# Retention pass of a two-layer diffusion backbone: output epilogue delayed by a tile, gate computed with Exp and Ln

## The chip, the cores and the metric

One Trainium2 chip, all 8 cores, each with one element of the batch and the same program. The metric is the device time of the slowest core in microseconds. The profile is that of the slowest core of one profiled execution.

## The reference

Two layers over 2048 latent tokens and 256 context tokens of width 1024. Each layer modulates and normalises its input, projects it, mixes tokens in three ways (retention, latent attention, pooling), projects the result back and adds it to the stream; then comes an MLP with squared ReLU. The change concerns the end of the retention branch, four heads of 64:

```python
def head_norm(o):
    of = o.astype(jnp.float32)
    mu = jnp.mean(of, axis=-1, keepdims=True)
    var = jnp.mean(jnp.square(of - mu), axis=-1, keepdims=True)
    return (of - mu) * lax.rsqrt(var + EPS)

def retention_out(o, g):
    B, L = o.shape[:2]
    return jax.nn.silu(g) * head_norm(o).reshape(B, L, RET_W).astype(g.dtype)
```

where `o` is the sum of a forward and a backward retention, computed in chunks of 128 tokens with a running state, and `g` is one of the projected column groups. `ret_l` goes, with the other two branches, through `w_out` into the residual.

## The kernel before

The stream `X` stays in SBUF as [128, 8, 2304] f32, features on partitions, and the modulated input `H` beside it in bf16. Tokens come in 18 tiles of 128 (`tb`) and 5 blocks (`BLK`): block 0 is the context (256 tokens, tiles 0 and 1), blocks 1 to 4 have 512 tokens (four tiles each). In layer 1 the context has no output, so 34 tiles in all have one.

Every instruction is recorded by a helper (`MM` line 370, `TR` 374, `ACT` 382, `TT` 385, `TS` 389, `STT` 394, `RSUM` 403, `RECIP` 406), so the profile's lines are those of helpers. An engine executes its list strictly in the order in which the helpers were called; the helper `_record` adds a semaphore wait where a buffer or a PSUM bank was last written or read elsewhere. For a PSUM bank also a read waits for a read by another engine. There is no scheduler: the order of the calls is the order of the work.

PSUM has banks 0 to 6 (`gen_banks`) and `psT` for transposes. `next_bank(list)` hands out the banks of a list in turn, by one counter for the whole program.

The retention pass of a layer runs first backwards (`p2A`, `p2B`, states only, kept in `snapB`) and then forwards, in the part that the diff touches. `p3A(tb)` (line 647) projects a tile: 16 matmuls of 512 columns with `Wret`, into two banks, `qk` (queries and keys) and `vg` (values and gate). VectorE rotates `qk` into `krf` (through `t1f`, `t2f`) and scales the keys into `kdt`; ScalarE casts the values into `vbt` and `krf` into `qkb`. `p3B(tb)` (line 670) transposes `qkb` into `psT`; ScalarE copies `qT` and `kT`, VectorE makes `qfT` and `qbT`; scores go to the bank `stb`, masked into `SD`; twelve small matmuls make the output in the bank `ob`, four the state's increment in `ub`; VectorE updates `Sst` and ScalarE casts it to `Sbf`. Then, in the same function, the epilogue: the head norm on VectorE and ScalarE (`st4`, `cen`, `sqf`), the gate `gtf` (lines 721 to 725: Exp on ScalarE; add, reciprocal and multiply on VectorE), their product `rout`, two transposes of it into `psT`, a copy into `mixr`. After the last tile of a block the output projection follows: for each of eight chunks of 128 output features two matmuls with `Wout_r` into a bank and `xupdate` (line 502), one VectorE instruction that adds the gated result to `X`. The banks of `stb`, `ob`, `ub` and of the output projection come from `next_bank([4, 5, 6])`.

The loop at lines 742 to 746 calls `p3A(tb + 1)` and then `p3B(tb)`. Buffers with two copies are chosen by `tb % 2`.

Of the kernel before, what the change touches and what calls it, by code (L numbers as in the profile page):

```python
# [239 lines left out]
def build_nc(stage=None):  # L240
# [272 lines left out]
    try:  # L513
      for l in range(2):
# [121 lines left out]
          SD = [ar.alloc("SD", [128, 4, 128], BF16) for _ in range(2)]  # L636
          st4 = [ar.alloc("st4", [128, 16], F32) for _ in range(2)]
          cen = [ar.alloc("cen", [128, 256], F32) for _ in range(2)]
          sqf = [ar.alloc("sqf", [128, 256], F32) for _ in range(2)]
          gtf = [ar.alloc("gtf", [128, 256], F32) for _ in range(2)]  # L640
          rout = [ar.alloc("rout", [128, 256], BF16) for _ in range(2)]
          mixr = [ar.alloc("mixr", [128, 2, 512], BF16) for _ in range(2)]
          MEMSET(Sst[:, :], 0.0, ["Sst"], eng="dve")
          MEMSET(Sbf[:, :], 0.0, ["Sbf"], eng="dve")
          p3 = {}

          def p3A(tb):
# [12 lines left out]
              if want_out:  # L660
                  rope_tok(qk.ap(0, 128, 0, 512), qk.key, tb, krf[i2][:, 0:512], ("krf", i2), i2, 8)
              else:
                  rope_tok(qk.ap(0, 128, 256, 512), qk.key, tb, krf[i2][:, 256:512], ("krf", i2), i2, 4)
              TT(kdt[i2][:, :].rearrange("p (h d) -> p h d", h=4), krf[i2][:, 256:512].rearrange("p (h d) -> p h d", h=4),
                 bc(wk[:, 0, :], 2, [128, 4, 64]), ALU.mult, [("krf", i2), "wk"], [("kdt", i2)])
              CP(vbt[i2][:, :], vg.ap(0, 128, 0, 256), [vg.key], [("vbt", i2)], eng="act")
              if want_out:
                  CP(qkb[i2][:, :], krf[i2][:, :], [("krf", i2)], [("qkb", i2)], eng="act")

          def p3B(tb):  # L670
              i2 = tb % 2
              bi = 0 if tb < 2 else 1 + (tb - 2) // 4
              t0b, nb = BLK[bi]
              want_out = bi in qblocks
              qk, vg = p3.pop(tb)
              if want_out:
                  for h in range(4):
                      TR(psT[0:64, h * 128:(h + 1) * 128], qkb[i2][:, h * 64:(h + 1) * 64], [("qkb", i2)], ["psT"])
                      TR(psT[0:64, (4 + h) * 128:(5 + h) * 128], qkb[i2][:, 256 + h * 64:256 + (h + 1) * 64], [("qkb", i2)], ["psT"])
                  pq = psT[0:64, 0:512].rearrange("p (h i) -> p h i", h=4)  # L680
                  pk = psT[0:64, 512:1024].rearrange("p (h i) -> p h i", h=4)
                  CP(qT[i2][:, :, :], pq, ["psT"], [("qT", i2)], eng="act")
                  CP(kT[i2][:, :, :], pk, ["psT"], [("kT", i2)], eng="act")
                  TT(qfT[i2][:, :, :], pq, tabQ[0:64, 0, :, :], ALU.mult, ["psT", "tabQ"], [("qfT", i2)])
                  TT(qbT[i2][:, :, :], pq, tabQ[0:64, 1, :, :], ALU.mult, ["psT", "tabQ"], [("qbT", i2)])
                  stb = next_bank([4, 5, 6])
                  for h in range(4):
                      MM(stb.ap(0, 128, h * 128, (h + 1) * 128), kT[i2][:, h, :], qT[i2][:, h, :], True, True,
                         [("kT", i2), ("qT", i2)], [stb.key])
                  TT(SD[i2][:, :, :], stb.ap(0, 128, 0, 512).rearrange("p (h i) -> p h i", h=4), Mtab[:, :, :], ALU.mult,  # L690
                     [stb.key, "Mtab"], [("SD", i2)])
                  ob = next_bank([4, 5, 6])
                  for h in range(4):
                      oc_ = ob.ap(0, 128, h * 64, (h + 1) * 64)
                      MM(oc_, qfT[i2][:, h, :], Sbf[:, h * 64:(h + 1) * 64], True, False, [("qfT", i2), "Sbf"], [ob.key])
                      MM(oc_, qbT[i2][:, h, :], snapB[:, tb, h * 64:(h + 1) * 64], False, False,
                         [("qbT", i2), ("snapB", tb)], [ob.key])
                      MM(oc_, SD[i2][:, h, :], vbt[i2][:, h * 64:(h + 1) * 64], False, True,
                         [("SD", i2), ("vbt", i2)], [ob.key])
              ub = next_bank([4, 5, 6])  # L700
              for h in range(4):
                  MM(ub.ap(0, 64, h * 64, h * 64 + 64), kdt[i2][:, h * 64:(h + 1) * 64], vbt[i2][:, h * 64:(h + 1) * 64],
                     True, True, [("kdt", i2), ("vbt", i2)], [ub.key])
              TT(Sst[:, :].rearrange("p (h d) -> p h d", h=4), Sst[:, :].rearrange("p (h d) -> p h d", h=4),
                 bc(G[0:64, 0, :], 2, [64, 4, 64]), ALU.mult, ["Sst", "G"], ["Sst"])
              TT(Sst[:, :], Sst[:, :], ub.ap(0, 64, 0, 256), ALU.add, ["Sst", ub.key], ["Sst"])
              CP(Sbf[:, :], Sst[:, :], ["Sst"], ["Sbf"], eng="act")
              if not want_out:
                  return
              s4_ = st4[i2]  # L710
              sk4 = ("st4", i2)
              o3 = ob.ap(0, 128, 0, 256).rearrange("p (h d) -> p h d", h=4)
              RSUM(s4_[:, 0:4], o3, [ob.key], [sk4])
              TS(s4_[:, 0:4], s4_[:, 0:4], -1.0 / 64.0, None, ALU.mult, None, [sk4], [sk4])
              c3 = cen[i2][:, :].rearrange("p (h d) -> p h d", h=4)
              TT(c3, o3, bc(s4_[:, 0:4], 2, [128, 4, 64]), ALU.add, [ob.key, sk4], [("cen", i2)])
              TT(sqf[i2][:, :], cen[i2][:, :], cen[i2][:, :], ALU.mult, [("cen", i2)], [("sqf", i2)])
              RSUM(s4_[:, 4:8], sqf[i2][:, :].rearrange("p (h d) -> p h d", h=4), [("sqf", i2)], [sk4])
              ACT(s4_[:, 4:8], s4_[:, 4:8], AF.Ln, [sk4, "epsb"], [sk4], bias=epsb[:, 1:2], scale=1.0 / 64.0)
# [537 lines left out]
```

How the kernel before makes its waits and increments, by code:

```python
            def run(ename, e):  # L164
                for o in self.ops[ename]:
                    for k, v in o.waits.items():
                        if k in ENGS:
                            e.wait_ge(sems[k], counts[k][v])
                        else:
                            e.wait_ge(sems[k], v)
                    if o.fn is None:
                        continue
                    ins = o.fn(e)
                    if o.dma_sem is not None:
                        ins.then_inc(sems[o.dma_sem], 16)
                    elif o.milestone:
                        ins.then_inc(sems[ename], 1)
```

## Time and profile before

| | us |
|---|---|
| two timed runs | 3874.9 and 4148.4, median 4011.7 |
| profiled execution | 3868.9 |
| its span, slowest core | 3867.4 |
| spans of the 8 cores | 3846.8 to 3867.4 |
| TensorE matmul busy | 2750.9 (71%) |
| VectorE busy | 1788.1 (46%) |
| ScalarE busy | 1287.6 (33%) |
| mean granted clock of the cores | 0.808 to 0.817 |

PE is TensorE's matmuls, PEld its weight loads, DVE is VectorE, ACT is ScalarE, SP and POOL issue the transfers. The granted clock is given as a share of TensorE's full speed. A row of a timeline is an instruction, or several alike that follow each other (x16); what stands in brackets is how long the engine was idle before it and which instruction on which engine ended that.

### The profile page before, as it was taken

The page shows a single profiled execution, that of the slowest core. Times are in us where ns is not written, and L with a number is a line of the kernel's source. Part 1 is how long each engine was busy: PE and PEld are TensorE (multiplying, and loading weights), DVE is VectorE, ACT ScalarE, POOL GpSimd, SP SyncE. Part 2 cuts the span into 40 slices and gives each one's busy share as a digit, 9 for nine tenths or more (in the row PEclk, how much of TensorE's full clock was granted, in tenths as well). Part 3 has the DMA queues.
Part 4 walks back from the last instruction along what each step waited for, and adds up shares of the span by engine and source line. Part 5 has one row for each costly group of instructions (what it writes and reads, how often), then busy time and mean ns, then how long its engine had stood idle before and what let it go on. Part 6 is the DMA issues. An engine that isn't in the chain of part 4 may idle for free.

```text
span 3867.4 us, 38961 instructions; the slowest of 8 cores (3846.8 to 3867.4 us)
## 1 busy us (share of the span) xinstructions
PE 2750.9 (71%) x12912; PEld 1201.5 (31%) x12912; DVE 1788.1 (46%) x2987; ACT 1287.6 (33%) x1863; POOL 54.2 (1%) x78
## 2 busy tenths in 40 slices
PE   1164446779979956999993644477798897599996
PEld 0122223333323312444441222243333332244442
DVE  1265553253353324555553655533534442455555
ACT  2321111037646652111115211111565575311112
POOL 0000000000000000000000000000000000000000
PEclk9586666578868968999996866666888797799998
DMA  8500001110000006333000100011100000321202
GB/s 186 86 1 0 1 0 19 33 23 1 1 1 1 1 1 109 67 65 52 15 1 2 42 1 1 1 19 33 22 1 1 1 1 1 66 44 28 39 1 87
DMA packets 58465, 101.21 MB, mean 26 GB/s; under 512 B 5792, under 2 KB 26528, under 8 KB 56992
## 3 DMA queue, kind: packets, MB, share of 16 engines
q0 software_dynamic: 49696, 73.73, 11.7%
q1 hardware_dynamic: 8576, 25.00, 2.0%
q8 instruction: 110, 1.80, 0.2%
q14 instruction: 83, 0.68, 0.1%
HBM read 164.06 MB, written 8.39 MB: 45 GB/s over the span
## 4 chain that ended last, share of the span: by engine, by line
PE 59%; DVE 14%; ACT 13%; issue 6%; DMA 5%; SPq 1%; DVEq 0%; ACTq 0%; POOL 0%; POOLq 0%
PE ps L370 55%; ACT PT L382 4%; PE psT L370 3%; ACT H L382 2%; ACT sq L382 2%; DVE gtf L406 2%; ACT rden L382 1%; DVE h L385 1%; DVE tmpf L394 1%; ACT rl L382 1%; DVE kTm L400 1%; DMA Wret<-w_in_ext 1%; SPq L119 1%; DVE t2f L385 1%; DVE Sst L385 1%
## 5 line engine op out<-in xcount | busy, mean ns | idle before, releaser
L394 DVE SCALAR_TENSOR_TENSOR X<-ps,modT,X 128x512 f32<-128x512 f32 (+1 forms) x790 | 564.1, 722 | 385.1 <-PE ps L370 333.6
L382 ACT ACTIVATE PT<-ps 128x1024 bf16<-128x1024 f32 (+1 forms) x584 | 565.2, 1016 | 273.9 <-PE ps L370 272.8
L370 PE MATMUL ps<-h,W 128*128 128x512 bf16 (+1 forms) x2304 | 494.3, 367 | 77.7 <-DVE h L385 77.7
L370 PE MATMUL ps<-H,W 128*128 128x512 bf16 (+1 forms) x2304 | 486.2, 370 | 45.1 <-DMA W<-w_ff 45.1
L382 ACT ACTIVATE rl<-ps 128x512 f32<-128x512 f32 (+1 forms) x288 | 165.2, 574 | 891.7 <-PE ps L370 885.0
L370 PE MATMUL ps<-qTh,kTm 96*128 96x512 bf16 (+1 forms) x1168 | 382.2, 414 | 40.7 <-ACT PT L382 40.7
L370 PE MATMUL ps<-PT,vaug 128*65 128x512 bf16 (+1 forms) x1168 | 377.3, 408 | 6.4 <-DVE mixh L385 4.8
L385 DVE TENSOR_TENSOR h<-rl 128x512 bf16<-128x512 f32 (+1 forms) x288 | 190.8, 663 | 369.5 <-ACT rl L382 369.5
L370 PEld LDWEIGHTS ps<-h,W 128*128 128x128 bf16 x2304 | 220.1, 98 | 340.3 <-issue 111.0
L370 PEld LDWEIGHTS ps<-H,W 128*128 128x128 bf16 x2304 | 226.4, 99 | 292.2 <-issue 49.9
L370 PE MATMUL ps<-Wret,H 128*128 128x512 bf16 x864 | 251.5, 453 | 51.3 <-DMA Wret<-w_in_ext 51.3
L370 PE MATMUL ps<-sq,ones 128*128 128x512 bf16 (+1 forms) x184 | 75.5, 590 | 222.1 <-ACT sq L382 222.1
L374 PE MATMUL psT<-ident,rout 128*128 128x128 bf16 x68 | 12.6, 288 | 255.3 <-DVE rout L385 255.3
L394 DVE SCALAR_TENSOR_TENSOR tmpf<-X,A,rs 128x512 f32<-128x512 f32 (+1 forms) x152 | 106.0, 709 | 185.8 <-ACT rs L382 169.0
L370 PEld LDWEIGHTS ps<-PT,vaug 128*65 128x65 bf16 x1168 | 138.4, 119 | 161.4 <-issue 49.7
L370 PEld LDWEIGHTS ps<-qTh,kTm 96*128 96x128 bf16 x1168 | 94.1, 102 | 284.4 <-issue 244.1
L370 PEld LDWEIGHTS ps<-Wret,H 128*128 128x128 bf16 x864 | 95.0, 115 | 181.3 <-issue 122.7
L394 DVE SCALAR_TENSOR_TENSOR X<-psT,modT,X 128x512 f32<-128x512 f32 (+1 forms) x74 | 52.9, 715 | 197.0 <-PE psT L370 197.0
L382 ACT ACTIVATE vbt<-ps 128x256 bf16<-128x256 f32 x72 | 27.6, 383 | 289.8 <-PE ps L370 199.8
L370 PE MATMUL ps<-mixp,Wout_p 64*128 64x512 bf16 (+1 forms) x288 | 116.1, 596 | 9.0 <-DVE mixp L385 9.0
L382 ACT ACTIVATE H<-tmpf,modT 128x512 bf16<-128x512 f32 (+1 forms) x152 | 104.6, 688 | 36.1 <-DVE tmpf L394 27.1
L370 PEld LDWEIGHTS ps<-sq,ones 128*128 128x128 bf16 x184 | 23.7, 138 | 272.7 <-issue 271.5
(146 smaller groups left out, 2630.8 us busy)
## 6 DMA issues: line engine op xcount, KB each, us to landing
W<-w_ff POOLq DMA_DIRECT2D x32, 1024.0 KB, 18.3
wada<-w_ada POOLq DMA_DIRECT2D x12, 2048.0 KB, 22.2
X<-xT SPq DMA_DIRECT2D x8, 1152.0 KB, 24.4
outT<-ost SPq DMA_DIRECT2D x32, 256.0 KB, 2.7
Wret<-w_in_ext POOLq DMA_DIRECT2D x2, 2048.0 KB, 19.4
ropeM<-ropeM SPq DMA_DIRECT2D x2, 2048.0 KB, 8.9
Wout_m<-w_out POOLq DMA_DIRECT2D x2, 1024.0 KB, 12.5
Wm<-w_in_ext POOLq DMA_DIRECT2D x2, 832.0 KB, 12.3
```

Source lines behind the costliest of these rows:

```text
L119: return e.dma_start(out=out, in_=in_)
L370: fw.op("pe", lambda e: e.matmul(out, lhsT, rhs, start=start, stop=stop), r, w)
L374: fw.op("pe", lambda e: e.transpose(out, in_, ident[0:p, 0:p]), list(r) + ["ident"], w)
L382: fw.op("act", lambda e: e.activation(out=out, in_=in_, func=func, **kw), r, w)
L385: fw.op(eng, lambda e: e.tensor_tensor(out=out, in0=in0, in1=in1, op=op), r, w)
L394: fw.op(eng, lambda e: e.scalar_tensor_tensor(out=out, in0=in0, scalar=scalar, in1=in1, op0=op0, op1=op1), r, w)
L400: fw.op(eng, lambda e: e.tensor_copy(out=out, in_=in_), r, w)
L406: fw.op("dve", lambda e: e.reciprocal(out=out, in_=in_), r, w)
```

## The change

The epilogue becomes a function `p3C`, called a tile later: the loop now calls `p3A(tb + 1)`, `p3B(tb)`, `p3C(tb - 1)`, and `p3C(17)` once at the end. The gate moves into `p3A`, and is computed as exp(-ln(1 + exp(-g))) by three ScalarE instructions; add and reciprocal on VectorE go. `gtf` has three copies, `sqf` goes and its place is taken by `mtmp`. The scores and the state's increment take bank 4, `ob` alternates between banks 5 and 6, and the output projection takes `next_bank([4])`.

```diff
+                  i3 = tb % 3
+                  gk = ("gtf", i3)
+                  ACT(gtf[i3][:, :], vg.ap(0, 128, 256, 512), AF.Exp, [vg.key], [gk], scale=-1.0)
+                  ACT(gtf[i3][:, :], gtf[i3][:, :], AF.Ln, [gk, "epsb"], [gk], bias=epsb[:, 2:3])
+                  ACT(gtf[i3][:, :], gtf[i3][:, :], AF.Exp, [gk], [gk], scale=-1.0)
+                  TT(gtf[i3][:, :], vg.ap(0, 128, 256, 512), gtf[i3][:, :], ALU.mult, [vg.key, gk], [gk])
 
           def p3B(tb):
...
-                  stb = next_bank([4, 5, 6])
+                  stb = Bank(*gen_banks[4])
...
-                  ob = next_bank([4, 5, 6])
+                  ob = Bank(*gen_banks[5 + (tb % 2)])
+                  p3o[tb] = ob
...
-              ub = next_bank([4, 5, 6])
+              ub = Bank(*gen_banks[4])
...
-              if not want_out:
+
+          def p3C(tb):
...
-              TT(sqf[i2][:, :], cen[i2][:, :], cen[i2][:, :], ALU.mult, [("cen", i2)], [("sqf", i2)])
-              RSUM(s4_[:, 4:8], sqf[i2][:, :].rearrange("p (h d) -> p h d", h=4), [("sqf", i2)], [sk4])
+              sq1 = mtmp[:, :, :].rearrange("p a i -> p (a i)")
+              TT(sq1, cen[i2][:, :], cen[i2][:, :], ALU.mult, [("cen", i2)], ["sqf1"])
+              RSUM(s4_[:, 4:8], sq1.rearrange("p (h d) -> p h d", h=4), ["sqf1"], [sk4])
               ACT(s4_[:, 4:8], s4_[:, 4:8], AF.Ln, [sk4, "epsb"], [sk4], bias=epsb[:, 1:2], scale=1.0 / 64.0)
               ACT(s4_[:, 4:8], s4_[:, 4:8], AF.Exp, [sk4], [sk4], scale=-0.5)
-              gk = ("gtf", i2)
-              ACT(gtf[i2][:, :], vg.ap(0, 128, 256, 512), AF.Exp, [vg.key], [gk], scale=-1.0)
-              TS(gtf[i2][:, :], gtf[i2][:, :], 1.0, None, ALU.add, None, [gk], [gk])
-              RECIP(gtf[i2][:, :], gtf[i2][:, :], [gk], [gk])
-              TT(gtf[i2][:, :], vg.ap(0, 128, 256, 512), gtf[i2][:, :], ALU.mult, [vg.key, gk], [gk])
...
-                      bank = next_bank([4, 5, 6])
+                      bank = next_bank([4])
...
               p3B(tb)
+              if tb >= 1:
+                  p3C(tb - 1)
+          p3C(NT - 1)
```

Three places show how the order of instructions changes. First ScalarE's list for one tile in the middle of layer 0, before; names are buffers, with the number of their allocation (`gtf_116` and `gtf_117` are the two copies of the gate, `ps_0` and `ps_1` are PSUM):

```order
L382 ACTIVATE vbt_96<-ps_0 128x256
L382 ACTIVATE qkb_98<-krf_88 128x512
L382 ACTIVATE qT_101<-psT 64x512
L382 ACTIVATE kT_103<-psT 64x512
L382 ACTIVATE Sbf_87<-Sst_86 64x256
L382 ACTIVATE st_69_111<-st_69_111,epsb_65 128x4
L382 ACTIVATE st_69_111<-st_69_111 128x4
L382 ACTIVATE gtf_117<-ps_1 128x256
L382 ACTIVATE mixr_121<-psT 128x2x128
```

and the same place with the change:

```order
L382 ACTIVATE vbt_96<-ps_0 128x256
L382 ACTIVATE qkb_98<-krf_88 128x512
L382 ACTIVATE gtf_114<-ps_0 128x256
L382 ACTIVATE gtf_114<-gtf_114,epsb_65 128x256
L382 ACTIVATE gtf_114<-gtf_114 128x256
L382 ACTIVATE qT_101<-psT 64x512
L382 ACTIVATE kT_103<-psT 64x512
L382 ACTIVATE Sbf_87<-Sst_86 64x256
L382 ACTIVATE st_68_110<-st_68_110,epsb_65 128x4
L382 ACTIVATE st_68_110<-st_68_110 128x4
L382 ACTIVATE mixr_120<-psT 128x2x128
```

The gate's one instruction behind the norm became three ahead of the copies `qT` and `kT`, and the norm's statistics are those of the other copy, of the tile before.

Second, VectorE's epilogue of a tile, from the state update to the next tile's rotation, before:

```order
L385 TENSOR_TENSOR Sst_86<-Sst_86,ps_0 64x256
L403 TENSOR_REDUCE st_68_110<-ps_2 128x4
L389 TENSOR_SCALAR st_68_110<-st_68_110 128x4
L385 TENSOR_TENSOR cen_112<-ps_2,st_68_110 128x256
L385 TENSOR_TENSOR sqf_114<-cen_112 128x256
L403 TENSOR_REDUCE st_68_110<-sqf_114 128x4
L389 TENSOR_SCALAR gtf_116<-gtf_116 128x256
L406 RECIPROCAL gtf_116<-gtf_116 128x256
L385 TENSOR_TENSOR gtf_116<-ps_0,gtf_116 128x256
L385 TENSOR_TENSOR cen_112<-cen_112,st_68_110 128x256
L385 TENSOR_TENSOR rout_118<-cen_112,gtf_116 128x256
L385 TENSOR_TENSOR t1f_90<-ps_0,cosD_76 128x512
```

and with the change:

```order
L385 TENSOR_TENSOR Sst_86<-Sst_86,ps_0 64x256
L403 TENSOR_REDUCE st_69_111<-ps_2 128x4
L389 TENSOR_SCALAR st_69_111<-st_69_111 128x4
L385 TENSOR_TENSOR cen_113<-ps_2,st_69_111 128x256
L385 TENSOR_TENSOR mtmp_81<-cen_113 128x256
L403 TENSOR_REDUCE st_69_111<-mtmp_81 128x4
L385 TENSOR_TENSOR cen_113<-cen_113,st_69_111 128x256
L385 TENSOR_TENSOR rout_118<-cen_113,gtf_114 128x256
L385 TENSOR_TENSOR t1f_90<-ps_0,cosD_76 128x512
```

Three gate instructions are gone from it, and it keeps its place between the state update and the next rotation.

Third, TensorE's output projection of a 512-token block, before (`ps_0`, `ps_1`, `ps_2` are banks 4, 5 and 6 here):

```order
L370 MATMUL ps_1<-mixr_121,Wout_r_75 128x512 x2
L370 MATMUL ps_2<-mixr_121,Wout_r_75 128x512 x2
L370 MATMUL ps_0<-mixr_121,Wout_r_75 128x512 x2
L370 MATMUL ps_1<-mixr_121,Wout_r_75 128x512 x2
L370 MATMUL ps_2<-mixr_121,Wout_r_75 128x512 x2
L370 MATMUL ps_0<-mixr_121,Wout_r_75 128x512 x2
L370 MATMUL ps_1<-mixr_121,Wout_r_75 128x512 x2
L370 MATMUL ps_2<-mixr_121,Wout_r_75 128x512 x2
```

and with the change, with what stands around it:

```order
L370 MATMUL ps_1<-vbt_96,SD_108 128x64
L370 MATMUL ps_0<-vbt_96,kdt_94 64x64 x4
L374 MATMUL psT<-ident_45,rout_118 128x128 x2
L370 MATMUL ps_0<-mixr_120,Wout_r_75 128x512 x16
L370 MATMUL ps_0<-Wret_74,H_44 128x512 x16
```

All sixteen write bank 4, and they still stand between the transposes of `rout` and the next projection.

## Rows read from the trace of the kernel before

**Rows 1.** The page's 40 equal slices: TensorE's busy share and granted clock, in tenths.
```profile
PE   1164446779979956999993644477798897599996
PEclk9586666578868968999996866666888797799998
```

**Rows 2.** Window 244 to 607: us, then PE, PEld, DVE, ACT, POOL busy, clock, DMA.
```profile
244.00:607.00 363.00, 169.99 (x898) 79.49 (x899) 203.32 (x393) 63.66 (x163) 0.00 (x0) 0.67 0.00 1
```

**Rows 3.** Groups: forms xcount | busy us, mean ns | idle before, releasers.
```profile
L394 DVE SCALAR_TENSOR_TENSOR X<-ps,modT,X 128x512 f32<-128x512 f32 x704 | 525.6, 751 | 354.0 <-PE ps L370 302.6
...
L406 DVE RECIPROCAL gtf<-gtf 128x256 f32<-128x256 f32 x34 | 59.6, 1753 | 3.9 <-DVE gtf L389 0.5
...
L374 PE MATMUL psT<-ident,rout 128*128 128x128 bf16 x68 | 12.6, 288 | 255.3 <-DVE rout L385 255.3
...
L382 ACT ACTIVATE gtf<-ps 128x256 f32<-128x256 f32 x34 | 12.4, 366 | 0.0
...
L382 ACT ACTIVATE rs<-ps,epsb 128x256 f32<-128x256 f32 x3 | 1.4, 475 | 6.3 <-PE ps L370 6.3
...
L382 ACT ACT_TABLE_LOAD x1 | 1.3, 1283 | 47.4 <-DMA cc<-cc 47.4
...
L382 ACT ACTIVATE rs<-rs 128x256 f32<-128x256 f32 x3 | 1.2, 416 | 0.3
```

**Rows 4.** Timeline of one tile, ScalarE and VectorE: start us, duration us, engine, what.
```profile
435.91 0.63 ACT L382 ACTIVATE qkb<-krf 128x512 bf16<-128x512 f32 x1 [0.34 <-DVE krf L385]
...
436.44 0.57 ACT L382 ACTIVATE qT<-psT 64x512 bf16<-64x512 bf16 x1
...
437.60 0.68 DVE L385 TENSOR_TENSOR qfT<-psT,tabQ 64x512 bf16<-64x512 bf16 x1 [1.25 <-ACT kT L382]
...
444.13 0.30 ACT L382 ACTIVATE st<-st,epsb 128x4 f32<-128x4 f32 x1 [1.77 <-DVE st L403]
...
444.51 0.20 ACT L382 ACTIVATE st<-st 128x4 f32<-128x4 f32 x1
...
447.69 0.41 DVE L385 TENSOR_TENSOR cen<-cen,st 128x256 f32<-128x256 f32 x1
...
448.21 0.42 DVE L385 TENSOR_TENSOR rout<-cen,gtf 128x256 bf16<-128x256 f32 x1
```

**Rows 5.** Timeline around the output projections of block 0 and of a block of 512.
```profile
287.37 3.65 PE L370 MATMUL ps<-mixr,Wout_r 128*128 128x256 bf16 x16 [0.62 <-ACT mixr L382]
...
288.06 3.55 DVE L394 SCALAR_TENSOR_TENSOR X<-ps,modT,X 128x256 f32<-128x256 f32 x8 [1.83 <-PE ps L370]
...
449.77 5.82 PE L370 MATMUL ps<-mixr,Wout_r 128*128 128x512 bf16 x16 [0.62 <-ACT mixr L382]
...
450.89 5.94 DVE L394 SCALAR_TENSOR_TENSOR X<-ps,modT,X 128x512 f32<-128x512 f32 x8 [2.25 <-PE ps L370]
...
455.44 3.62 PE L370 MATMUL ps<-Wret,H 128*128 128x512 bf16 x16
```

**Rows 6.** Timeline, TensorE: the pairs of `rout` transposes of four tiles.
```profile
410.17 0.37 PE L374 MATMUL psT<-ident,rout 128*128 128x128 bf16 x2 [7.46 <-DVE rout L385]
...
429.92 0.37 PE L374 MATMUL psT<-ident,rout 128*128 128x128 bf16 x2 [7.46 <-DVE rout L385]
...
448.78 0.37 PE L374 MATMUL psT<-ident,rout 128*128 128x128 bf16 x2 [7.46 <-DVE rout L385]
...
472.78 0.37 PE L374 MATMUL psT<-ident,rout 128*128 128x128 bf16 x2 [7.46 <-DVE rout L385]
```

**Rows 7.** Windows of 1 us, columns as in rows 2.
```profile
415.00:416.00 1.00, 1.00 (x4) 0.39 (x3) 0.79 (x3) 0.00 (x0) 0.00 (x0) 0.60 0.00 0
419.00:420.00 1.00, 0.35 (x4) 0.10 (x1) 1.00 (x3) 0.00 (x0) 0.00 (x0) 0.61 0.00 0
432.00:433.00 1.00, 1.00 (x5) 0.33 (x3) 0.00 (x0) 0.00 (x0) 0.00 (x0) 0.56 0.00 0
453.00:454.00 1.00, 1.00 (x5) 0.34 (x3) 0.90 (x2) 0.00 (x0) 0.00 (x0) 0.82 0.00 0
```

More of the change, by code:

```diff
@@ L638, in build_nc @@
           cen = [ar.alloc("cen", [128, 256], F32) for _ in range(2)]
-          sqf = [ar.alloc("sqf", [128, 256], F32) for _ in range(2)]
-          gtf = [ar.alloc("gtf", [128, 256], F32) for _ in range(2)]
+          gtf = [ar.alloc("gtf", [128, 256], F32) for _ in range(3)]
           rout = [ar.alloc("rout", [128, 256], BF16) for _ in range(2)]
@@ L645, in build_nc @@
           p3 = {}
+          p3o = {}
           def p3A(tb):
@@ L674, in p3B @@
               want_out = bi in qblocks
-              qk, vg = p3.pop(tb)
+              p3.pop(tb)
               if want_out:
@@ L707, in p3B @@
               CP(Sbf[:, :], Sst[:, :], ["Sst"], ["Sbf"], eng="act")
-              if not want_out:
+          def p3C(tb):
+              i2 = tb % 2
+              bi = 0 if tb < 2 else 1 + (tb - 2) // 4
+              t0b, nb = BLK[bi]
+              if bi not in qblocks:
                   return
+              ob = p3o.pop(tb)
               s4_ = st4[i2]
@@ L716, in p3B @@
               TT(c3, o3, bc(s4_[:, 0:4], 2, [128, 4, 64]), ALU.add, [ob.key, sk4], [("cen", i2)])
-              TT(sqf[i2][:, :], cen[i2][:, :], cen[i2][:, :], ALU.mult, [("cen", i2)], [("sqf", i2)])
-              RSUM(s4_[:, 4:8], sqf[i2][:, :].rearrange("p (h d) -> p h d", h=4), [("sqf", i2)], [sk4])
+              sq1 = mtmp[:, :, :].rearrange("p a i -> p (a i)")
+              TT(sq1, cen[i2][:, :], cen[i2][:, :], ALU.mult, [("cen", i2)], ["sqf1"])
+              RSUM(s4_[:, 4:8], sq1.rearrange("p (h d) -> p h d", h=4), ["sqf1"], [sk4])
               ACT(s4_[:, 4:8], s4_[:, 4:8], AF.Ln, [sk4, "epsb"], [sk4], bias=epsb[:, 1:2], scale=1.0 / 64.0)
               ACT(s4_[:, 4:8], s4_[:, 4:8], AF.Exp, [sk4], [sk4], scale=-0.5)
-              gk = ("gtf", i2)
-              ACT(gtf[i2][:, :], vg.ap(0, 128, 256, 512), AF.Exp, [vg.key], [gk], scale=-1.0)
-              TS(gtf[i2][:, :], gtf[i2][:, :], 1.0, None, ALU.add, None, [gk], [gk])
-              RECIP(gtf[i2][:, :], gtf[i2][:, :], [gk], [gk])
-              TT(gtf[i2][:, :], vg.ap(0, 128, 256, 512), gtf[i2][:, :], ALU.mult, [vg.key, gk], [gk])
+              i3 = tb % 3
+              gk = ("gtf", i3)
               TT(c3, c3, bc(s4_[:, 4:8], 2, [128, 4, 64]), ALU.mult, [("cen", i2), sk4], [("cen", i2)])
-              TT(rout[i2][:, :], cen[i2][:, :], gtf[i2][:, :], ALU.mult, [("cen", i2), gk], [("rout", i2)])
+              TT(rout[i2][:, :], cen[i2][:, :], gtf[i3][:, :], ALU.mult, [("cen", i2), gk], [("rout", i2)])
               mb = mixr[bi % 2]
```

## The prediction

> **What bounds the kernel now.** I read the page's slices first. TensorE is the busiest engine, but in slices 4 to 6 and 24 to 26 its digit falls to 4 and its granted clock to 6 [rows 1]. These slices hold the retention pass that the diff touches, once in each layer. In the first of them (244 to 607 us) TensorE is busy 170 of 363 us, VectorE 203, ScalarE 64 [rows 2]: nobody is full, so the pass is a chain of waits. The groups say which: the transposes of `rout` find TensorE idle for 255.3 us in all, 34 pairs and about 7.5 us each, released by VectorE's `rout` [rows 3]. The rest of the kernel is not touched (only the turn of the bank counter differs after the pass, by a multiple of every list length except those of 5, 6 and 7 banks; I price that at nothing).
>
> The timeline of one tile gives the chain. After the bursts of projection matmuls for tile tb+1, ScalarE casts `qkb` (435.91) and then copies `qT` and `kT`; VectorE multiplies `qfT` (437.60), and so on to the output `ob` and the state; then head norm, gate, `rout` (448.21), and only then TensorE's transposes of `rout` and the next projection [rows 4, 6]. From one pair of `rout` transposes to the next it takes 19.75 or 18.86 us [rows 6]; twenty such periods in both layers average 19.06. Where the output projection stands between two pairs it takes 24.00 [rows 6], five of them average 24.05. So a 512-token output projection costs 5.0 us of the chain.
>
> **The change, part by part.** There are 34 tiles with an output (18 in layer 0, 16 in layer 1) and 9 output projections: block 0 with 256 tokens once, and 512 tokens eight times.
>
> 1. *Delaying the epilogue (p3C) by a tile.* In the program order of every engine p3C(tb-1) stands right behind p3B(tb), where p3C(tb) stood. VectorE runs in order, and the head norm of tile tb-1 starts after the state update of tile tb, as the head norm of tile tb did. The `rout` transposes stay behind p3B's matmuls and ahead of the next projection, so TensorE waits for VectorE's whole norm as before. The delay itself earns nothing: 0 us. It only changes which tile is normalised.
>
> 2. *Gate out of the epilogue.* The second small activation of `st` ends at 444.51 + 0.20 = 444.71; the normalising multiply starts only at 447.69, since the gate's add, the reciprocal (1753 ns [rows 3]) and the multiply stand ahead of it. Without them it starts about 0.11 after the activation, as `qfT` stands behind `kT`, at 444.82. `rout` follows 0.52 later: 445.34 for 448.21 [rows 4]. That is 2.87 us a tile, all of it on the chain: 34 x 2.87 = 97.6 us. What is late next is the norm itself, for it is serial.
>
> 3. *Gate into p3A.* ScalarE now runs Exp, Ln, Exp on 128x256 between `qkb` and `qT`, each needing the one before. Exp from PSUM costs 366 ns. Exp from SBUF costs 416, as the row `rs<-rs` of that shape. No row has Ln with a bias from SBUF; `rs<-ps,epsb` is Ln with a bias at that size from PSUM, 475 [rows 3]. The least it can be is 366, the most is 475 with the 50 ns that separate 416 from 366: 525. A dependent activation starts 0.08 after the end of the one before (444.13 + 0.30 to 444.51), an independent one 0.10 before that end (`qT` at 436.44 against 435.91 + 0.63) [rows 4]. So `qT` is later by 0.37 + 0.08 + 0.50 + 0.08 + 0.42 - 0.10 = 1.35 us (1.2 to 1.4), and `qfT` after `kT` with it. All of it is on the chain, since ScalarE is waited for there: 34 x 1.35 = 45.9 us. If it were hidden entirely the term would be 0; I see nothing that hides it. The gate's multiply on VectorE (0.43) starts about 0.1 after the last Exp and is over about 0.5 before `kT` is, so it costs nothing; without that cover it would be 14 us in all. The page "ScalarE: Activation LUTs" of the Trainium skill (What happens when an `exp` ACTIVATE runs) says that every function takes 0.833 ns for each element of a lane; by that alone the three would cost 0.64 us and the sum would be some 24 us lower. Rows 3 speak against it: such an instruction of 256 elements takes 366 ns and more here, because of a fixed part that a dependent chain pays each time.
>
> 4. *One bank for the output projection.* This is the part that costs. Before, the eight pairs of matmuls took three banks in turn and ran ahead of VectorE: first matmul at 449.77, the next projection at 455.44, so 5.67 us [rows 5]. `next_bank([4])` makes the second pair wait until VectorE has read the first. One turn is: first matmul to the start of the X update, 450.89 - 449.77 = 1.12 at the low clock [rows 5]; the update, 0.75 [rows 3]; release to the next matmul, 0.14 (`rout` ends at 448.64, its transpose starts at 448.78 [rows 4, 6]). Together 2.01. Until the next projection can start: 7 x 2.01 + 0.85 (the last pair, two at 0.427) = 14.9 us for 5.67. Moreover the projection behind it now starts at the low clock, where today the output projection had warmed it up (453.2, the window's mean 0.82 [rows 7]). So I count from the period: the first output matmul comes 0.83 later after the transposes than a projection would, so the step is 0.83 + 14.9 = 15.7 where it was 5.0: 10.7 us more, for 6 projections, 64.2 us. Two groups end the pass and have nothing behind them: 7 x 2.01 + 1.12 + 0.75 = 15.9, where it was 450.89 + 5.94 - 449.77 = 7.1: 8.8 each, 17.6. Block 0: a turn is 288.06 - 287.37 = 0.69, 0.48 for the update (eight take 3.55 us, overlapping a little) and 0.14, so 1.31; 7 x 1.31 + 0.43 = 9.6 for 3.5, and some 0.4 for the colder burst: 6.5. In sum 88.3 us. The lower end is a warm ping-pong, below.
>
> 5. *Banks of the rest.* Scores and state share bank 4: the state's matmuls already wait for `SD` through the output matmuls. `ob` alternates between 5 and 6, and its reader is a tile behind: no wait. The squares in `mtmp` replace a buffer of the same size: 0.
>
> Sum against the profiled execution's own time, 3868.9 (span 3867.4): 3868.9 - 97.6 + 45.9 + 88.3 = 3905.5, so **3905 us**. The two runs shown are 3874.9 and 4148.4, their median 4011.7; the profiled execution agrees with the lower one, and that is the kind my number is for.
>
> **The clock.** The low level 0.50 is 1.2 GHz, 1.0 is 2.4. In the tile shown the clock rose at 432.9, 2.9 us into the burst; at 415.8, some 5.5 us into the burst that follows 410.17; and at 453.2 it rose during today's dense output projection. It fell at 419.2, in the tile's small matmuls, in a microsecond of which TensorE was busy 0.35 [rows 6, 7]. The ping-pong is such a broken stretch too, with 0.85 of matmul stream in each 2.01 us, and it begins at the low level; I take it that it stays there. The Trainium skill's "TensorE: Matmul & The Clock Gate" (A second HAM failure mode: psum-queue depth-cycling) says that micro-idles between groups of matmuls, as banks are cycled, make the clock go back and forth; by that the sum would lie between mine and the next rival's.
>
> **Rivals.**
> - *Warm ping-pong.* If the clock rises early in it, a turn is 0.22 + 0.37 + 0.10 + 0.75 + 0.14 = 1.58; until the next projection 7 x 1.58 + 0.43 = 11.5, and that projection stays warm: 5.6 more for each of 6, 5.3 for 2, 4 for block 0, in sum 48: 3865 us. For it: today's output projection begins at the low level as well and is at the high one from 453.2 on [rows 7]. Against: that one is dense, and the clock fell at 419.2 within a working tile.
> - *A shorter gap keeps the clock up* (this one ends faster than before). TensorE's idle of 7.5 us becomes 4.6. If the clock then lasts into the next burst, its first half runs 8 x 0.21 = 1.7 us faster in 25 tiles: 3905 - 43 = 3862. With the warm ping-pong 3822. Against: in rows 7 it has fallen before the gap begins, during the small matmuls, which stay.
> - *The burst meets the clock worse* (slower by 2%). With a shorter period each burst may start so that the clock rises only at its end. The tile where it rose 5.5 us in took 19.75, against 18.86 [rows 6]. If every tile were such a one, and its transposes cold as well (0.3): 34 x 1.2 = 41 us, 3946. It decides when the rise comes over 5 us after the burst's start; today that holds in one tile of four.
> - *The gate is a table switch.* If Exp and Ln needed a table load in between (1283 ns [rows 3]), two more per tile add 87 us: 3992. Against: one load in the whole trace, although `st` takes Ln and Exp in turn.
>
> **How the numbers follow.** Forecast as summed, 0.50; warm ping-pong 0.20; clock held through the gap 0.14; clock met worse 0.13; table switch or something like it 0.03. Range 3850 to 3940: the lower end is the warm ping-pong (3865) less 5 for the cheapest Ln chain and 10 for some bursts that find the clock up, the upper one most of the way to the worse clock. Two per cent, about what a measurement of this kernel can tell from no change, is 77 us: below 3792 I leave 0.05, above 3946 0.11, within 0.84.
>
> **What would show it.** Right: `RECIPROCAL gtf` gone; TensorE's idle before the `rout` transposes about 4.6 us (255 us down to 157); periods of plain tiles about 17.5; `qfT` 1.35 us later after `qkb`; each X update in the pass preceded by a wait of some 1.2 us for TensorE, first output matmul to next projection 14.9 us, granted clock 0.5 in it. Wrong: that stretch at 6 to 8 us (then the bank costs nothing and the time is near 3820), a clock of 1.0 in it, or plain tiles below 16.5 us (then the delay itself hides something, which I deny).

## The result, and the profile after

| | us |
|---|---|
| changed kernel, 15 runs | 3913.8 to 4178.4, median 3949.1 |
| kernel before, 14 runs beside them | 3870.0 to 4148.4, median 3876.2 |
| ratio changed / before | 1.0104, 95% interval 1.0073 to 1.0135 |
| forecast | 3905 for 3868.9, a ratio of 1.009; range 3850 to 3940 |

The change makes the kernel 1% slower. In seven of the 15 runs, at 4022 to 4178 us, and in the profiled execution (3996.6 us on its slowest core), the cores of one die or of both ran at a lower clock, as happens to the kernel before too (three of its 14 lie above 3980), and the ratio leaves such runs out. The median of all 15, 3949.1, lies above the range: it is the eighth, with these seven above it and seven at 3913.8 to 3917.7, inside the range, below it.

All rows below are of core 7, in the die that was not disturbed, the core whose rows stood ahead of the prediction. Its span grew by 3908.9 - 3867.4 = 41.5 us.

Where it went: the forward half of the retention pass, from its first projection to the first matmul of the next pass, took 376.9 us in layer 0 and 341.6 in layer 1 before, and takes 396.3 and 362.3 now. In layer 0 it ran from 244.47 to 621.33; TensorE's rows at its two ends are now:

```profile
240.66 8.77 PE L370 MATMUL ps<-Wret,H 128*128 128x512 bf16 x32
...
636.94 17.87 PE L370 MATMUL ps<-Wu,H 128*128 128x256 bf16 x144 [7.47 <-DMA Wu<-w_in_ext]
```

That is 19.4 and 20.7 us, together 40.1 of the 41.5 us; outside it next to nothing moved. Core 7 had the longest pass of all cores before. On average of the eight cores the two halves together took 715.5 us, and on average of cores 4 to 7 they take 761.3 now: 45.8 more.

The groups that answer to [rows 3]:

```profile
L370 PE MATMUL ps<-mixr,Wout_r 128*128 128x512 bf16 x128 | 64.7, 609 | 61.2 <-DVE X L394 56.3 <-ACT mixr L382 5.0
...
L382 ACT ACTIVATE gtf<-gtf,epsb 128x256 f32<-128x256 f32 x34 | 17.2, 507 | 3.1
...
L382 ACT ACTIVATE gtf<-gtf 128x256 f32<-128x256 f32 x34 | 14.1, 416 | 3.4 <-ACT gtf L382 0.4
...
L374 PE MATMUL psT<-ident,rout 128*128 128x128 bf16 x68 | 12.6, 288 | 155.6 <-DVE rout L385 155.6
...
L382 ACT ACTIVATE gtf<-ps 128x256 f32<-128x256 f32 x34 | 12.5, 369 | 0.0
...
L382 ACT ACT_TABLE_LOAD x1 | 1.3, 1283 | 46.5 <-DMA cc<-cc 46.5
```

TensorE's idle before the `rout` transposes fell from 255.3 to 155.6 us. The reciprocal is gone. The new wait stands in the output projection: 61.2 us of TensorE idle, 56.3 of it released by VectorE's update of `X`. There is still one table load.

A tile, ScalarE, VectorE and TensorE, against [rows 4] and these two rows of the same tile before:

```profile
437.64 0.38 PE L370 MATMUL ps<-qT,kT 64*128 64x128 bf16 x4 [1.99 <-ACT kT L382]
...
441.43 0.41 DVE L385 TENSOR_TENSOR Sst<-Sst,ps 64x256 f32<-64x256 f32 x1 [1.62 <-PE ps L370]
```

and now:

```profile
431.26 0.63 ACT L382 ACTIVATE qkb<-krf 128x512 bf16<-128x512 f32 x1
...
431.79 0.37 ACT L382 ACTIVATE gtf<-ps 128x256 f32<-128x256 f32 x1
...
432.25 0.51 ACT L382 ACTIVATE gtf<-gtf,epsb 128x256 f32<-128x256 f32 x1
...
432.85 0.42 ACT L382 ACTIVATE gtf<-gtf 128x256 f32<-128x256 f32 x1
...
433.18 0.57 ACT L382 ACTIVATE qT<-psT 64x512 bf16<-64x512 bf16 x1
...
433.37 0.43 DVE L385 TENSOR_TENSOR gtf<-ps,gtf 128x256 f32<-128x256 f32 x1 [1.68 <-ACT gtf L382]
...
434.33 0.68 DVE L385 TENSOR_TENSOR qfT<-psT,tabQ 64x512 bf16<-64x512 bf16 x1 [0.54 <-ACT kT L382]
...
434.37 0.38 PE L370 MATMUL ps<-qT,kT 64*128 64x128 bf16 x4 [2.96 <-ACT kT L382]
...
438.19 0.41 DVE L385 TENSOR_TENSOR Sst<-Sst,ps 64x256 f32<-64x256 f32 x1 [1.65 <-PE ps L370]
...
441.28 0.20 ACT L382 ACTIVATE st<-st 128x4 f32<-128x4 f32 x1
...
441.59 0.42 DVE L385 TENSOR_TENSOR cen<-cen,st 128x256 f32<-128x256 f32 x1 [0.79 <-ACT st L382]
...
442.11 0.42 DVE L385 TENSOR_TENSOR rout<-cen,gtf 128x256 bf16<-128x256 f32 x1
...
442.69 0.37 PE L374 MATMUL psT<-ident,rout 128*128 128x128 bf16 x2 [4.60 <-DVE rout L385]
```

Three activations stand between `qkb` and `qT` now, and from the start of `qkb` to that of `qfT` it is 3.07 us, where it was 1.69: 1.38 more. The gate's multiply (433.37) fits in front of `qfT` without delaying it; VectorE still waits 0.54 us for `kT`. TensorE, whose score matmuls wait for `kT` too, stands idle 2.96 us there, for 1.99. Behind the last small activation the normalising multiply starts at once (0.11 after its end), and from the state's addition (438.19) to `rout` it is 3.92 us for 6.78: 2.86 less. The transposes still wait for `rout`, 4.60 us.

The output projection of a 512-token block, against [rows 5]:

```profile
373.64 0.37 PE L374 MATMUL psT<-ident,rout 128*128 128x128 bf16 x2 [4.60 <-DVE rout L385]
...
374.64 1.01 PE L370 MATMUL ps<-mixr,Wout_r 128*128 128x512 bf16 x2 [0.62 <-ACT mixr L382]
...
375.76 0.75 DVE L394 SCALAR_TENSOR_TENSOR X<-ps,modT,X 128x512 f32<-128x512 f32 x1 [2.27 <-PE ps L370]
...
376.66 1.01 PE L370 MATMUL ps<-mixr,Wout_r 128*128 128x512 bf16 x2 [1.01 <-DVE X L394]
...
388.76 1.01 PE L370 MATMUL ps<-mixr,Wout_r 128*128 128x512 bf16 x2 [1.00 <-DVE X L394]
...
389.56 4.76 PE L370 MATMUL ps<-Wret,H 128*128 128x512 bf16 x16
```

A pair of matmuls (the row's 1.01 us), 0.11 us later the update of `X` that reads the only bank (0.75), and 0.15 us after its end the next pair: a turn every 2.02 us. From 374.64 to the next projection at 389.56 it is 14.92 us, for 5.67 before.

Windows, columns as in [rows 2]:

```profile
374.00:389.00 15.00, 7.34 (x16) 1.09 (x16) 5.26 (x7) 0.38 (x1) 0.00 (x0) 0.50 0.00 0
389.00:394.00 5.00, 5.00 (x18) 1.95 (x16) 1.95 (x4) 0.00 (x0) 0.00 (x0) 0.71 0.00 0
```

Over the whole ping-pong (this exchange between TensorE and VectorE through one bank) the granted clock is 0.50, that is 1.2 GHz, and it rises only in the dense projection behind it. It is 0.50 in all nine output projections of this core.

Two pairs of `rout` transposes, a plain tile apart:

```profile
406.56 0.37 PE L374 MATMUL psT<-ident,rout 128*128 128x128 bf16 x2 [4.60 <-DVE rout L385]
...
424.92 0.37 PE L374 MATMUL psT<-ident,rout 128*128 128x128 bf16 x2 [4.60 <-DVE rout L385]
```

18.36 us here; 21 plain periods (from pair to pair, with no output projection between) on this core average 17.84, where its 23 before average 19.09. The six with a 512-token output projection average 33.34, where they averaged 24.01.

Averages over the plain periods of all cores show one place that the single tile does not. From `qfT` to the state's addition, where TensorE does the tile's small matmuls, it was 3.67 us before (3.45 in the tiles with a granted clock near 1.0, 3.83 to 3.86 in those below 0.8), at a mean of 0.85. On cores 4 to 7 it is now 3.86 us at 0.61: no tile has the short form any more.

### The profile page after: what moved, and what is told of

It reads as the page before. It is cut to its first block, busy times and chain, and to the rows that moved or that the text cites. A ratio compares the mean times of both kernels' runs of the same rounds, so it can differ in the third digit from the quotient of the medians.

```text
span 3996.6 us, 39045 instructions; the slowest of 8 cores (3901.7 to 3996.6 us)
## 1 busy us (share of the span) xinstructions
PE 2872.4 (72%) x12912; PEld 1221.0 (31%) x12912; DVE 1723.7 (43%) x2919; ACT 1318.9 (33%) x1931; POOL 54.2 (1%) x78
## 3 DMA queue, kind: packets, MB, share of 16 engines
q0 software_dynamic: 49696, 73.73, 11.5%
## 4 chain that ended last, share of the span: by engine, by line
PE 60%; ACT 14%; DVE 13%; issue 6%; DMA 4%; SPq 1%; DVEq 0%; ACTq 0%; POOL 0%; POOLq 0%
PE ps L370 57%; ACT PT L382 4%; PE psT L370 3%; ACT sq L382 2%; ACT H L382 2%; DVE X L394 1%; ACT rden L382 1%; DVE h L385 1%; DVE tmpf L394 1%; ACT rl L382 1%; DVE kTm L400 1%; DMA Wret<-w_in_ext 1%; SPq L119 1%; DVE t2f L385 1%; DVE cen L385 1%
## 5 line engine op out<-in xcount | busy, mean ns | idle before, releaser
L370 PE MATMUL ps<-h,W 128*128 128x512 bf16 (+1 forms) x2304 | 542.7, 392 | 72.6 <-DVE h L385 72.6
L370 PE MATMUL ps<-H,W 128*128 128x512 bf16 (+1 forms) x2304 | 534.2, 395 | 45.1 <-DMA W<-w_ff 45.1
L370 PEld LDWEIGHTS ps<-h,W 128*128 128x128 bf16 x2304 | 230.9, 102 | 372.3 <-issue 256.3
L370 PEld LDWEIGHTS ps<-H,W 128*128 128x128 bf16 x2304 | 237.6, 103 | 328.5 <-issue 205.1
L370 PE MATMUL ps<-Wret,H 128*128 128x512 bf16 x864 | 262.8, 469 | 49.9 <-DMA Wret<-w_in_ext 49.9
L374 PE MATMUL psT<-ident,rout 128*128 128x128 bf16 x68 | 12.6, 289 | 155.6 <-DVE rout L385 155.6
L370 PE MATMUL ps<-mixr,Wout_r 128*128 128x512 bf16 (+1 forms) x144 | 69.4, 584 | 67.0 <-DVE X L394 61.4
```

The source lines that it names most:

```text
L370: fw.op("pe", lambda e: e.matmul(out, lhsT, rhs, start=start, stop=stop), r, w)
L374: fw.op("pe", lambda e: e.transpose(out, in_, ident[0:p, 0:p]), list(r) + ["ident"], w)
```

## The experiments

The theory: the three terms of the sum are independent and add up (single bank +88, gate out -98, gate into p3A +46), and the delay by itself earns nothing. The rivals: the single bank is harmless or warm (the clock rises in it), the delay earned the gain, the activations are hidden. All ratios are to the kernel before, on the same chip. Beside them stands the length of the pass: the two forward halves of a profiled execution together, averaged over all cores or over those named, as above (715.5 us before; 761.3 with the whole change).

**One part alone: the single bank.**

```diff
-                      bank = next_bank([4, 5, 6])
+                      bank = next_bank([4])
```

> The kernel before, with only the output projection's banks cut from three to one. My sum (part 4): a turn of 2.01 us at the low clock, 88 us more in all, so a ratio of 1.023. Rival warm ping-pong: a turn of 1.58 us, 48 us more, 1.012, with a granted clock of 1.0 in the turns. Rival that the bank costs nothing because the pass waits elsewhere: 1.000.

Measured 1.0234 (1.0211 to 1.0257), which is 91 us. On its slowest core the turn and its length are those of the changed kernel:

```profile
371.39 1.01 PE L370 MATMUL ps<-mixr,Wout_r 128*128 128x512 bf16 x2 [0.63 <-ACT mixr L382]
...
373.41 1.01 PE L370 MATMUL ps<-mixr,Wout_r 128*128 128x512 bf16 x2 [1.01 <-DVE X L394]
...
386.32 4.79 PE L370 MATMUL ps<-Wret,H 128*128 128x512 bf16 x16
```

2.02 us a turn, 14.93 us until the next projection. Both rivals fall: 1.012 lies outside the interval. The pass takes 807.9 us, 92.4 more.

**One part alone: the gate.** The four old instructions behind the norm go, and into `p3A` come

```diff
+                  ACT(gtf[i2][:, :], vg.ap(0, 128, 256, 512), AF.Exp, [vg.key], [gk], scale=-1.0)
+                  ACT(gtf[i2][:, :], gtf[i2][:, :], AF.Ln, [gk, "epsb"], [gk], bias=epsb[:, 2:3])
+                  ACT(gtf[i2][:, :], gtf[i2][:, :], AF.Exp, [gk], [gk], scale=-1.0)
+                  TT(gtf[i2][:, :], vg.ap(0, 128, 256, 512), gtf[i2][:, :], ALU.mult, [vg.key, gk], [gk])
```

> The kernel before, with only the gate changed: Exp, Ln, Exp in p3A and no add and reciprocal, epilogue not delayed, three banks. My sum (parts 2 and 3): 97.6 off, 45.9 back on the chain through qT, so 52 us less, ratio 0.987; TensorE idle before the rout transposes 4.6 us, qfT about 1.35 us later after qkb. Rival that the three activations are hidden: 98 us less, 0.975. Rival that the delay is what earned the gain: about 1.000.

Measured 0.9887 (0.9852 to 0.9922), 44 us less. The chain is as forecast (core 1):

```profile
399.71 0.63 ACT L382 ACTIVATE qkb<-krf 128x512 bf16<-128x512 f32 x1 [0.34 <-DVE krf L385]
...
402.79 0.68 DVE L385 TENSOR_TENSOR qfT<-psT,tabQ 64x512 bf16<-64x512 bf16 x1 [0.54 <-ACT kT L382]
...
411.14 0.37 PE L374 MATMUL psT<-ident,rout 128*128 128x128 bf16 x2 [4.60 <-DVE rout L385]
```

`qfT` 3.08 us after `qkb`, 4.60 us of idle before the transposes. The pass takes 672.5 us, 43.0 less. The two single parts add up to 1.0234 + 0.9887 - 1 = 1.0121, and the whole change, with the delay, is 1.0104: the intervals overlap.

This run also shows the longer small matmuls: from `qfT` to the state's addition 3.86 us at a mean clock of 0.61, as in the changed kernel, while the single bank alone leaves them at 3.66 and 0.85. They belong to the gate's three activations.

**The whole change, but with three banks.** This is the delay and the gate.

```diff
-                      bank = next_bank([4])
+                      bank = next_bank([4, 5 + (tb % 2), 2 * ((tb + 1) % 2) + 1])
```

> The changed kernel with the output projection on three banks again (4, the one of 5 and 6 that is free, and the values' bank of the next tile, already read). My theory says that the delay earns nothing, so this is e2_gate again: 52 us less than before, ratio 0.987, and 88 us less than the changed kernel. Rival that the delay hides part of the norm: clearly below e2_gate, by over 10 us. Rival that the single bank is harmless: 1.010, as the changed kernel.

Measured 0.9878 (0.9852 to 0.9904), the same as the gate alone. So the delay, as the change makes it, is worth 0 within 0.004. Against the changed kernel the three banks are worth 1.0104 - 0.9878 = 0.0226, 88 us.

The pass is sharper than the ratios: it takes 670.5 us, so the delay takes off 2.0 us, and 92.4 - 43.0 - 2.0 = 47.4 for the three parts stands against 45.8 for the whole change.

**Two banks.**

```diff
-                      bank = next_bank([4])
+                      bank = next_bank([4, 5 + (tb % 2)])
```

> The changed kernel with the output projection on two banks (4 and the free one of 5 and 6). My theory: a turn of 2.01 us now serves two chunks, so 1.0 us each where the single bank takes 2.0 and three banks 0.74 (VectorE's pace); first output matmul to the next projection 7.7 us for 14.9, so about 20 us above e3_three: ratio 0.993. Rival that it is the number of banks and not the wait: halfway between e3_three and the changed kernel, 0.999.

Measured 0.9919 (0.9883 to 0.9955). The rival's 0.999 is outside. That is 16 us above three banks, but those intervals overlap; the pass tells them apart, with 684.3 us (cores 0 to 3) for 670.5, 13.8 more. TensorE's rows show why (core 0):

```profile
378.15 1.86 PE L370 MATMUL ps<-mixr,Wout_r 128*128 128x512 bf16 x4 [0.62 <-ACT mixr L382]
...
380.16 1.87 PE L370 MATMUL ps<-mixr,Wout_r 128*128 128x512 bf16 x4 [0.15 <-DVE X L394]
...
382.18 1.65 PE L370 MATMUL ps<-mixr,Wout_r 128*128 128x512 bf16 x4 [0.15 <-DVE X L394]
```

It writes two pairs, and a turn of 2.01 us serves both chunks.

**The gate's form.** The gate in `p3A` as above, but with add and reciprocal on VectorE in place of Ln and the second Exp.

```diff
+                  ACT(gtf[i2][:, :], vg.ap(0, 128, 256, 512), AF.Exp, [vg.key], [gk], scale=-1.0)
+                  TS(gtf[i2][:, :], gtf[i2][:, :], 1.0, None, ALU.add, None, [gk], [gk])
+                  RECIP(gtf[i2][:, :], gtf[i2][:, :], [gk], [gk])
```

> The gate in p3A as in e2_gate, but with the old add and reciprocal on VectorE instead of Ln and Exp; epilogue not delayed, three banks. My theory: on the chain the old form costs its Exp, add, reciprocal and multiply ahead of qfT, so qfT is about 2.0 us later than before where e2_gate made it 1.4 later, and 2.9 a tile is won behind the norm as there: about 29 us less than before, ratio 0.992. Rival that VectorE's part fits into its wait for kT (1.25 us): the reciprocal alone is longer, but then up to 0.985.

Measured 0.9919 (0.9888 to 0.9949), 31 us less than before; the intervals of this and of the gate alone overlap, so the ratios do not tell the two forms apart; the rows do. VectorE's rows, between `kdt` and `qfT` (core 3):

```profile
311.83 0.42 DVE L385 TENSOR_TENSOR kdt<-krf,wk 128x256 bf16<-128x256 f32 x1
...
312.83 0.29 DVE L389 TENSOR_SCALAR gtf<-gtf 128x256 f32<-128x256 f32 x1 [0.57 <-ACT gtf L382]
...
313.22 1.75 DVE L406 RECIPROCAL gtf<-gtf 128x256 f32<-128x256 f32 x1
...
315.08 0.42 DVE L385 TENSOR_TENSOR gtf<-ps,gtf 128x256 f32<-128x256 f32 x1
...
315.42 0.67 DVE L385 TENSOR_TENSOR qfT<-psT,tabQ 64x512 bf16<-64x512 bf16 x1
```

From `kdt` to `qfT` it is 3.59 us, where the changed kernel has 3.06 (its `kdt` starts 0.01 after `qkb`): Ln is the cheaper form by 0.5 us a tile. The pass takes 693.5 us, 21.0 more than with Ln. Here `qfT` waits for the reciprocal and its multiply, not for `kT`, and 1.9 of the 2.9 us won behind the norm are paid again.

**The gate where the engines wait anyway.** Not delayed, three banks, the four old instructions gone; the three activations behind the copy `kT` in `p3B`, the multiply behind the state's scaling.

```diff
                   CP(kT[i2][:, :, :], pk, ["psT"], [("kT", i2)], eng="act")
+                  ACT(gtf[i2][:, :], vg.ap(0, 128, 256, 512), AF.Exp, [vg.key], [gk], scale=-1.0)
+                  ACT(gtf[i2][:, :], gtf[i2][:, :], AF.Ln, [gk, "epsb"], [gk], bias=epsb[:, 2:3])
+                  ACT(gtf[i2][:, :], gtf[i2][:, :], AF.Exp, [gk], [gk], scale=-1.0)
...
+                  TT(gtf[i2][:, :], vg.ap(0, 128, 256, 512), gtf[i2][:, :], ALU.mult, [vg.key, gk], [gk])
```

> The kernel before with the gate as Exp, Ln, Exp, but issued in p3B behind the copy kT, where ScalarE waits about 4.4 us for the state, and its multiply on VectorE ahead of the state's addition, where VectorE waits 1.6 us for TensorE. Not delayed, three banks. My theory: the 45.9 us of part 3 are only a matter of the place on ScalarE, so the whole 98 us are won: ratio 0.975, periods of plain tiles about 16.2 us. Rival that a shorter period meets the clock worse: 0.98 or more.

Measured 0.9778 (0.9753 to 0.9802): 86 us less than before and 42 less than the gate in `p3A`. The pass takes 628.9 us, 43.6 less than with the gate in `p3A`. Most of part 3's 46 us is a matter of place, and so are the longer small matmuls: from `qfT` to the state's addition it is 3.68 us at a mean clock of 0.78 again. The missing 12 us of the 98 stand in the projections: a burst takes 6.09 us on average of all cores, where it took 5.51 before, and `qkb` starts 0.43 us later after the `rout` transposes. On the slowest core ten of the 23 plain periods are 17.0 us, and their average is 16.57 and not 16.2. Two bursts of its slowest core:

```profile
399.98 0.37 PE L374 MATMUL psT<-ident,rout 128*128 128x128 bf16 x2 [4.61 <-DVE rout L385]
...
400.14 6.43 PE L370 MATMUL ps<-Wret,H 128*128 128x512 bf16 x16
...
416.99 0.37 PE L374 MATMUL psT<-ident,rout 128*128 128x128 bf16 x2 [4.61 <-DVE rout L385]
...
423.85 3.62 PE L370 MATMUL ps<-Wret,H 128*128 128x512 bf16 x16
```

The burst at 400.14 took 6.43 us, and its period was 17.01; the one at 423.85, behind an output projection in which the clock had risen, took 3.62. So in this kernel the bursts did meet the clock worse, as the rival says, but by some 12 us where that rival needed 41.

**A delay that overlaps.** Two functions are split: `p3A` into the projection's matmuls and the rest, `p3C` into the norm and the transposes with the output projection.

```diff
               if tb + 1 < NT:
                   p3A(tb + 1)
+              if tb >= 1:
+                  p3C(tb - 1)
+              if tb + 1 < NT:
+                  p3A2(tb + 1)
               p3B(tb)
               if tb >= 1:
-                  p3C(tb - 1)
+                  p3D(tb - 1)
```

`p3A` is the sixteen matmuls, `p3A2` the rotation and the casts, `p3C` the norm up to `rout`, `p3D` the rest; the gate is placed as in the experiment before, with three banks.

> A delay that overlaps: projections of tile tb+1 first on TensorE, then the norm of tile tb-1 on VectorE and ScalarE ahead of the rotation of tile tb+1, then the rest of p3B with the gate hidden as in e4_hidden, the rout transposes at the end; three banks. My theory: the delay of the changed kernel earned nothing only because the norm stayed between the state and the transposes. Here TensorE does not wait for rout any more; the loop is then VectorE's norm (3.9 us), rotation and the tile's middle part, a period of 11.5 to 12.5 us for 19.06, some 220 us less than before: ratio 0.94. Rival that the norm would only be moved to another place of the same chain: the period of e4_hidden (16.1 to 17.0), ratio 0.978.

Measured 0.9457 (0.9422 to 0.9493), about 210 us less than before, the fastest of all together with the next one; the pass takes 513.3 us (cores 4 to 7). Core 7:

```profile
307.41 0.68 DVE L385 TENSOR_TENSOR qfT<-psT,tabQ 64x512 bf16<-64x512 bf16 x1 [1.25 <-ACT kT L382]
...
310.80 0.39 PE L374 MATMUL psT<-ident,rout 128*128 128x128 bf16 x2
...
310.98 0.41 DVE L385 TENSOR_TENSOR Sst<-Sst,ps 64x256 f32<-64x256 f32 x1 [1.02 <-PE ps L370]
...
310.99 5.04 PE L370 MATMUL ps<-Wret,H 128*128 128x512 bf16 x16
...
314.90 0.43 DVE L385 TENSOR_TENSOR rout<-cen,gtf 128x256 bf16<-128x256 f32 x1
...
315.24 0.68 DVE L385 TENSOR_TENSOR t1f<-ps,cosD 128x512 f32<-128x512 f32 x1
...
319.37 0.68 DVE L385 TENSOR_TENSOR qfT<-psT,tabQ 64x512 bf16<-64x512 bf16 x1 [1.25 <-ACT kT L382]
```

```profile
L374 PE MATMUL psT<-ident,rout 128*128 128x128 bf16 x68 | 13.1, 295 | 8.6 <-DVE rout L385 8.6
```

The transposes (310.80) follow the tile's last matmuls without a wait, 8.6 us of idle in all for 255.3. While TensorE projects, VectorE adds to the state (310.98) and goes straight through the norm to `rout` (314.90); then it rotates (315.24). The period, from `qfT` to `qfT`, is 11.96 us here; most are 12.25, and the average is 12.15. Periods with an output projection are 20.0 to 21.0 us, 8.3 more than a plain one and not 5.0: VectorE's eight updates of `X` now stand ahead of the next norm (at one of them they run from 394.75 to 401.08, and the norm starts at 401.00). That is some 20 us for six of them, about what separates 0.946 from the 0.94 expected.

**The transposes in front.** The same, but `p3D(tb - 1)` directly behind `p3C(tb - 1)`. The output projection's third bank is then the other one of 5 and 6, because the values' bank of the running tile has not been read yet.

> As e5_pipe, but the transposes of rout, their copy and the output projection stand behind the norm and ahead of the rotation of tile tb+1, not behind p3B. TensorE then waits for the norm behind its projection. Two estimates: as e5_pipe within 1 per cent if the norm ends while the projection runs (4.4 us against 3.6 to 6.4); if the norm ends last in most tiles, each tile is about 0.4 to 1 us longer than in e5_pipe, 14 to 34 us more.

Measured 0.9460 (0.9414 to 0.9506), the same; the pass takes 518.7 us, 5 more. The periods (core 0) mostly alternate between 11.1 and 12.9 us, average 12.1. Where the transposes stand hardly counts; that the norm lies beside the projection does.

## Why the prediction was wrong in its range, and what of it held

The direction, the parts and their mechanism held: the sum gave a ratio of 1.009, and measured is 1.010. The time that is measured is another matter: the median is 3949.1 us, above the range of 3850 to 3940.

- *The step that failed.* The prediction named the two runs shown, 3874.9 and 4148.4, took the lower one as "the kind my number is for", and gave the upper kind neither a term in the sum nor room in the range. That term was put at nothing without a reason. Seven of the 15 runs of the changed kernel are of that kind, 4022 to 4178 us, and they push the median to the eighth run, 33 us above the seven that lie at 3914 to 3918. What makes a run one of them stays open here, and so does whether the change makes them more frequent (seven of 15, against three of 14). How far the median landed outside is luck: with one more run like the lower seven it would have been 3918, with one more like the upper ones 4022.
- *The term that was mis-sized.* Part 3 counted 1.35 us a tile, 45.9 in all, for the path from `qkb` to `qfT`, and nothing behind it. That path measures 1.38. But the three activations also put off TensorE's small matmuls (in the tile shown it is idle 2.96 us in front of the scores, for 1.99), and these then run at a granted clock of 0.61 for 0.85: 0.19 us a tile more, 6.5 us over 34 tiles. Another 0.07 us stands in front of `qkb`, 2.4 us. So plain periods fell from 19.03 to 17.81 us on average, by 1.22 and not by 1.52, some 10 us less in all. Shown: the gate alone has the longer stretch, the single bank alone does not, and the gate behind `kT` does not either. That the clock is lower because the small matmuls start later is an argument from these runs; none changes their start by itself.

What held:

- *What bounds.* A chain of waits in the retention pass, and next to nothing outside it: 40.1 of core 7's 41.5 us lie there.
- *Part 1, the delay is worth 0.* Shown: gate alone 0.9887, gate and delay 0.9878, and 672.5 against 670.5 us for the pass. The experiment that overlaps the norm shows the reason. A step called later in program order gains only where the engine's own order puts it beside other work; here it stood at the same place of VectorE's list.
- *Part 2, 2.87 us a tile.* Measured 2.86; idle before the transposes 155.6 us, forecast 157.
- *Part 3's prices.* Ln is 507 ns, inside 366 to 525 and nearer the upper end. The Trainium skill's equal price of 0.833 ns an element for every function ("ScalarE: Activation LUTs", Step-by-step: what each stage is for) is the rate of a filled pipe and does not give these times: at 256 elements rows of 369, 416 and 507 ns stand beside each other, with the source and the bias as what differs. The gate's multiply was hidden, as said.
- *Part 4, 88.3 us.* Shown three ways: 91 us alone, 88 as the difference to three banks, and 14.92 us from first output matmul to the next projection for a forecast of 14.9. The clock stayed at 0.50 in it, against the warm rival. Per projection 33.34 - 17.84 = 15.5 us, forecast 15.7.
- *Readings that are slightly off.* The prediction's averages leave out some periods: all 23 plain ones of core 7 average 19.09 (it says 19.06 for twenty), all six with a 512-token projection 24.01 (24.05 for five). The clock rose at 453.35 and not at 453.2. The warm rival's 5.6 us for each of six should be 11.5 - 5.67 = 5.8. None moves a forecast by over 1.5 us.

Of the rivals, the warm ping-pong and the table switch are ruled out. The clock held through the shorter gap did not come: in the changed kernel the granted clock is 0.50 from the state's addition to the transposes in every tile, as it was before. Bursts that meet the clock worse did not come in the changed kernel either, where a burst takes 5.54 us on average for 5.51; they came in the kernel with the gate behind `kT`.

## What to carry to other kernels

A pipeline stage called one iteration later hides nothing if it keeps its place in each engine's list: check what stands beside it on the engine that is waited for, and move it there. A PSUM bank given up to hold a delayed result has a price where it is missed: with one bank the matmuls, the update and the two handovers stand in a row for each chunk (2.02 us for 0.74 here), with two banks little is left of the price (13.8 us of the pass, where one bank costs 90.8), and banks whose content has already been read by then are often free. A chain of small activations belongs where ScalarE waits, not where it is waited for. And a forecast of a median needs the spread of the runs in its range, not only the run that was read.

## What the runs showed of the hardware

TensorE's clock did not rise in 15 us of a ping-pong of two matmuls in each 2.02 us: 0.50 throughout, neither rising nor going back and forth, in all nine of core 7 (the one of block 0 is shorter, 9.8 us). I had given the warm one a chance of 0.20.

What I had not expected is how exactly a tile's steps on ScalarE and VectorE repeat: from `qkb` to `qfT` 1.68 to 1.69 us on average in the three kernels that leave it alone, 3.07 in each of the four with the three activations in `p3A`. TensorE's steps do not: the projection burst of sixteen equal matmuls takes 3.62 to 6.43 us in the rows shown, and the stretch of small matmuls 3.45 to 3.86, by the clock that it meets. So a change on another engine arrives in full on its own rows, and the sum still misses by what TensorE's clock does behind it.
